# Three slots for gathered U rows instead of four, and five slots for the dense tiles of U and V instead of four

## The chip, the cores and the metric

The kernel runs on one core of one Trainium2 chip. The metric is the device time of one execution in microseconds; the median of three runs is compared. One further execution was taken by the hardware profiler, and every row shown here is from that one. All arithmetic is float32 (parts of the first projection use rounded operands).

## The reference, cut to what matters

One layer of a streaming encoder for 3 blocks of 128 tokens (block 0: the sample streams, blocks 1 and 2: the prompt). After two kinds of attention, an output projection and a layer norm comes the part that the change touches, a layer of single-neuron experts:

```python
q = x @ w_q                                   # 8 heads, two halves of 128
s1, i1 = top_k(q[half 0] @ subkeys[0], 16)    # 128 keys each
s2, i2 = top_k(q[half 1] @ subkeys[1], 16)
top, pos = top_k(s1[:, None] + s2[None, :], 16)
eidx = i1 * 128 + i2 at pos                   # 16 of 16384 experts for each head and token
g = softmax(top)
act = gelu(x . u_tab[eidx]) * g               # u_tab, v_tab: 16384 x 2048
y = sum over heads and picks of act * v_tab[eidx]
out = layer_norm(alpha * x + y)
```

## The kernel before

Blocks 0 and 2 of the program's numbering fetch their U rows by index, and block 2 its V rows too. Block 1's U products, and the V sums of blocks 0 and 1, are computed densely: all 16384 rows of U and of V pass through SBUF as 128 tiles of 128 experts each (1 MB a tile), and a matrix of gates that is zero for experts that were not picked does the choosing.

So there are two streams of 1 MB transfers:

- **Gathered rows.** `gather_u(i)` on GpSimd (POOL), line 580, fetches for each of 128 tokens the row of its pick `i % 16` in place `i // 16` (16 places of 16 picks, 256 gathers) into one of `U_SLOTS` slots. It waits for `u_dotted`, that is, until VectorE (DVE) has done the dot that last used the slot, `U_SLOTS` dots earlier. `dot(i)`, line 1599, is the product of that row with x1. `gather_v(j)`, line 595, fetches 128 V rows in the same way into 2 slots of its own (`V_SLOTS`), and for the last `LAST_ADDS` = 24 rows also into the U slots, which are free by then; `add_row(j)`, line 1660, adds them up on DVE.
- **Dense tiles.** `load_tile(t)`, line 452, is issued by SyncE (SP) into a ring of `RING` = 4 slots, when the tile four places earlier has been used (`tile_used`). TensorE (PE) uses U tiles at line 1255 and V tiles in `use_tile`, line 1278.

The order on each engine is written out by hand. On DVE the dots stand between the steps of the top-16 choices: `dots_and_choice(p, grp, j)` does two dots after each of eight consecutive steps of `choose(grp, j)`; the steps ahead of these (the top 16 of each half) and behind them have none. In order: place 0 with choice (0, 1); place 1 among the residual adds and the first layer norm of blocks 1 and 2; place 2 with choice (0, 2); place 3; place 4 with choice (0, 3); places 5, 6 and 7 with choices (1, 0), (1, 1) and (1, 2); then choice (1, 3) without dots and `weigh(7)` (line 1609). Only then can PE turn the picks of block 0 (`turn_picks(0)`, line 1226), which stands ahead of U tile `HOT_AT[0]` = 70. From there 8 tokens a tile are placed by one-hot matrices that DVE makes (`hot_token`) and PE multiplies (`place_token`, line 1238): tiles 70 to 85 for block 0 and 94 to 109 for block 1, with one dot for 8 tokens. ACT computes the gelu of a place (line 832) in order with its copies of the query (line 790), for which PE waits.

When PE has used U tile 128, the V tiles follow, and POOL, which has done U gathers 0 to `TOGETHER + U_SLOTS - 1`, begins to fetch V rows and the rest of the U rows in turn. At the end DVE adds the last V rows (the last few inside the layer norm, `last_row`), adds the dense sums (line 1670) and does the last layer norms.

Of the kernel before, what the change touches and what calls it, by code (L numbers as in the profile page):

```python
# [31 lines left out]
P = 128  # L32
# [13 lines left out]
K = 16  # L46
# [7 lines left out]
X_PARTS = 4  # L54
U_SLOTS = 4
V_SLOTS = 2
# [49 lines left out]
def build(nc, x_t, x_rows, w_heads, kd_cache, ks_cache, vd_cache, vs_cache, w_out, lam_vecs, subln,  # L106
          ln1, ln2, w_q, subkeys, peer_u, peer_v, u_tiles, y_out, kd_out, ks_out, v_out, a_kept, s_kept):
    ctx = ExitStack()
    with ctx:
# [3 lines left out]
        def sem(name):  # L113
            return ctx.enter_context(nc.semaphore(name))
# [80 lines left out]
        def v_place(j):  # L195

            if j < V_ALONE:
                return j % V_SLOTS, j // V_SLOTS + 1
            turn, at = divmod(j - V_ALONE, V_ROWS)
            if at < U_SLOTS:  # L200
                return V_SLOTS + at, PLACES * K // U_SLOTS + turn + 1
            return at - U_SLOTS, V_ALONE // V_SLOTS + turn + 1

# [11 lines left out]
        tile = [ln_rows[:, 0, :], ln_rows[:, 1, :], cache[:, 0:2, :].rearrange("p a n -> p (a n)"),  # L215
                  cache[:, 2:4, :].rearrange("p a n -> p (a n)")]

# [87 lines left out]
        ring_loaded = [sem(f"ring_loaded{i}") for i in range(RING)]  # L305
        tile_loaded = [sem(f"tile_loaded{i}") for i in range(RING)]
        a_loaded = [sem(f"a_loaded{i}") for i in range(A_SLOTS)]
# [52 lines left out]
        def _(sp):  # L360
# [89 lines left out]
            def load_tile(t):  # L450
                src = u_tiles[t] if t < TILES else peer_v[(t - TILES) * P:(t - TILES + 1) * P, :]
                sp.dma_start(tile[t % RING], src).then_inc(tile_loaded[t % RING], 16)

# [12 lines left out]
            load_tile(3)  # L466
            for t in range(RING, TILES):
                sp.wait_ge(tile_used, t - RING + 1)
                load_tile(t)
# [4 lines left out]
            for t in range(TILES):  # L474
                sp.wait_ge(tile_used, TILES + t - RING + 1)
                load_tile(TILES + t)
                c = t // A_CHUNK
                if t % A_CHUNK == A_CHUNK - 1 and 1 <= c < TILES // A_CHUNK - 1:
                    load_a(c + 1)
                if t == 40:  # L480
                    sp.dma_start(ln2_rows, ln2).then_inc(ln_loaded, 16)
# [9 lines left out]
        def _(pool):  # L491
# [84 lines left out]
            def gather_u(i):  # L576

                p, k = i // K, i % K
                pool.wait_ge(u_dotted, i + 1)
                pool.indirect_dma_start(  # L580
                    out=u_row[k % U_SLOTS], out_offset=None, in_=peer_u,
                    in_offset=bass.IndirectOffsetOnAxis(ap=idx_u[:, p % 2, k:k + 1], axis=0),
                ).then_inc(u_loaded[k % U_SLOTS], 16)

            def gather_v(j):

                q, k = j // K, j % K
                slot = v_place(j)[0]
                if j < V_ALONE:
                    pool.wait_ge(v_added, j + 1)  # L590
                elif j < V_ALONE + U_SLOTS:
                    pool.wait_ge(u_dotted, PLACES * K + j - V_ALONE + 1)
                else:
                    pool.wait_ge(v_added, j + 1 - U_SLOTS)
                pool.indirect_dma_start(  # L595
                    out=v_row[slot], out_offset=None, in_=peer_v,
                    in_offset=bass.IndirectOffsetOnAxis(ap=idx_v[:, q % 2, k:k + 1], axis=0),
                ).then_inc(v_loaded[slot], 16)
# [352 lines left out]
        def _(pe):  # L951
# [294 lines left out]
            for t in range(TILES):  # L1246
                for b in range(DENSE):
                    if t == HOT_AT[b]:
                        turn_picks(b)
                c = t // A_CHUNK  # L1250
                pe.wait_ge(tile_loaded[t % RING], (t // RING) * 16 + 16)
                if t % A_CHUNK == 0 and c >= S_BANKS:
                    pe.wait_ge(s_ready, c - S_BANKS + 1)
                for d in range(DT):
                    mm = pe.matmul(bank[3 + c % S_BANKS][:, t % A_CHUNK * P:(t % A_CHUNK + 1) * P],  # L1255
                                   tile[t % RING][:, d * P:(d + 1) * P], x1T_block1[:, d, :], start=(d == 0),
                                   stop=(d == DT - 1))
                mm.then_inc(tile_used, 1)
                for b in range(DENSE):
                    for n in tokens_after(b, t):  # L1260
                        place_token(b, n)
# [3 lines left out]
            def use_tile(t, blocks):  # L1265

                at = TILES + t
                if 0 in blocks:
                    pe.wait_ge(tile_loaded[at % RING], (at // RING) * 16 + 16)
                c = t // A_CHUNK  # L1270
# [5 lines left out]
                for b in blocks:  # L1276
                    for j in range(4):
                        mm = pe.matmul(bank[4 * b + j][:, :], coefs[b], tile[at % RING][:, j * 512:(j + 1) * 512],  # L1278
                                       start=(t == 0), stop=(t == TILES - 1), skip_group_check=True)
# [14 lines left out]
        def _(dve):  # L1294
# [297 lines left out]
            def dot(i):  # L1592

                p, k = i // K, i % K
                if k == 0 and p >= 2:
                    dve.wait_ge(gelu_ready, p - 1)
                slot = k % U_SLOTS
                dve.wait_ge(u_loaded[slot], (i // U_SLOTS) * 16 + 16)
# [228 lines left out]
```

## Time and profile before

| | us |
|---|---|
| median of 3 runs | 2554.8 (2553.94 to 2559.31) |
| the profiled execution, its own time | 2557.82 |
| its span in the profile | 2556.1 |
| PE busy in it | 2325.6 |
| DVE busy | 1468.8 |
| POOL busy | 642.0 |
| ACT busy | 379.9 |

The profiled execution is 3.0 us longer than the median. A busy PE is not a PE at its peak: its matmuls are pipelined and their ends are modelled. DMA transfers have no engine of their own in the table; the profile gives the share of the 16 DMA engines that is busy, and the time from the issue of a transfer to its landing.

### The profile page before, as it was taken

The page shows a single profiled execution, that of the slowest core. Times are in us where ns is not written, and L with a number is a line of the kernel's source. Part 1 is how long each engine was busy: PE and PEld are TensorE (multiplying, and loading weights), DVE is VectorE, ACT ScalarE, POOL GpSimd, SP SyncE. Part 2 cuts the span into 40 slices and gives each one's busy share as a digit, 9 for nine tenths or more (in the row PEclk, how much of TensorE's full clock was granted, in tenths as well). Part 3 has the DMA queues.
Part 4 walks back from the last instruction along what each step waited for, and adds up shares of the span by engine and source line. Part 5 has one row for each costly group of instructions (what it writes and reads, how often), then busy time and mean ns, then how long its engine had stood idle before and what let it go on. Part 6 is the DMA issues. An engine that isn't in the chain of part 4 may idle for free.

```text
span 2556.1 us, 29215 instructions
## 1 busy us (share of the span) xinstructions
PE 2325.6 (91%) x11802; PEld 1688.2 (66%) x11802; DVE 1468.8 (57%) x2342; ACT 379.9 (15%) x657; POOL 642.0 (25%) x470
## 2 busy tenths in 40 slices
PE   8999999988988948888799798999999999999991
PEld 8999999956734848787789798644444444444440
DVE  3333333343676777677699396254555555555558
ACT  3333333331102101000023131000000000000001
POOL 2000000000132343222203112233333434434332
PEclk9999999998998979999999899999999999999996
DMA  6443344365996999999999999999999999999995
GB/s 255 144 141 139 140 140 142 144 251 211 383 402 262 408 368 404 421 414 421 421 377 364 424 394 391 386 417 411 413 418 410 409 411 412 414 410 409 396 393 208
DMA packets 129924, 861.41 MB, mean 337 GB/s; under 512 B 14752, under 2 KB 14880, under 8 KB 33824
## 3 DMA queue, kind: packets, MB, share of 16 engines
q1 hardware_dynamic: 63360, 425.88, 42.0%
q0 software_dynamic: 56960, 408.97, 39.5%
q10 hardware_dynamic: 9504, 25.17, 2.5%
q8 instruction: 69, 1.13, 0.2%
q14 instruction: 31, 0.25, 0.0%
HBM read 833.75 MB, written 26.21 MB: 336 GB/s over the span
## 4 chain that ended last, share of the span: by engine, by line
DMA 43%; PE 34%; DVE 12%; issue 5%; POOL 4%; ACT 1%; DVEq 0%; SPq 0%; ACTq 0%; POOLq 0%
DMA scratch<-peer_v,idx_v 25%; DMA arena<-peer_u,idx_u 14%; PE bank L1255 7%; DVE scratch L1660 5%; PE bank L1097 4%; PE bank L975 4%; PE bank L976 3%; PE bank L979 3%; PE bank L1238 3%; POOL arena L580 2%; PE bank L997 2%; PE bank L993 2%; PE bank L994 2%; DMA cache<-u_tiles 2%; DMA arena<-peer_v,idx_v 1%
## 5 line engine op out<-in xcount | busy, mean ns | idle before, releaser
L1599 DVE CUSTOM_DVE_ANT_0 arena<-arena,x 128x2048 f32<-128x2048 f32 x256 | 584.7, 2292 | 211.7 <-DMA arena<-peer_u,idx_u 211.6
L580 POOL DMA_INDIRECT arena<-peer_u,idx_u x256 | 346.4, 1353 | 714.6 <-DVE dots L1599 673.2
L1660 DVE SCALAR_TENSOR_TENSOR scratch<-scratch,gate 128x2048 f32<-128x2048 f32 x112 | 263.3, 2351 | 379.2 <-DMA scratch<-peer_v,idx_v 378.8
L595 POOL DMA_INDIRECT scratch<-peer_v,idx_v x112 | 228.9, 2044 | 465.6 <-DVE scratch L1660 446.9
L1255 PE MATMUL bank<-scratch,cache 128*128 128x128 f32 x2048 | 250.4, 283 | 57.2 <-DMA cache<-u_tiles 57.2
L1255 PEld LDWEIGHTS bank<-scratch,cache 128*128 128x128 f32 x2048 | 241.9, 198 | 63.8 <-DMA cache<-u_tiles 63.7
L1255 PE MATMUL bank<-scratch,ln_rows 128*128 128x128 f32 x2048 | 241.0, 277 | 34.0 <-DMA ln_rows<-u_tiles 32.2
L1311 DVE TENSOR_TENSOR arena_rounded<-arena,w_high 128x1024 fp32r<-128x1024 f32 x96 | 114.5, 1230 | 266.4 <-ACT w_high L662 266.4
L1255 PEld LDWEIGHTS bank<-scratch,ln_rows 128*128 128x128 f32 x2048 | 233.1, 192 | 39.8 <-DMA ln_rows<-u_tiles 37.7
L1278 PE MATMUL bank<-ln_rows,scratch 128*128 128x512 f32 x512 | 230.1, 592 | 0.7 <-ACT scratch L840 0.7
L1278 PE MATMUL bank<-cache,scratch 128*128 128x512 f32 x512 | 230.0, 592 | 0.0
L1278 PE MATMUL bank<-cache,arena 128*128 128x512 f32 x512 | 230.0, 592 | 0.0
L1278 PE MATMUL bank<-ln_rows,arena 128*128 128x512 f32 x512 | 230.0, 592 | 0.0
L975 PE MATMUL bank<-x_high,w_high 128*128 128x384 f32 x512 | 178.2, 348 | 13.8 <-DVE arena_rounded L1305 11.2
L1278 PEld LDWEIGHTS bank<-ln_rows,scratch 128*128 128x128 f32 x512 | 97.2, 190 | 122.9 <-issue 122.0
L1278 PEld LDWEIGHTS bank<-ln_rows,arena 128*128 128x128 f32 x512 | 97.3, 190 | 122.5 <-issue 122.5
L1278 PEld LDWEIGHTS bank<-cache,scratch 128*128 128x128 f32 x512 | 97.3, 190 | 122.5 <-issue 122.5
L1278 PEld LDWEIGHTS bank<-cache,arena 128*128 128x128 f32 x512 | 97.3, 190 | 122.5 <-issue 122.5
L979 PE MATMUL bank<-x_high,arena_rounded 128*128 128x384 f32 x512 | 171.7, 335 | 0.0
L976 PE MATMUL bank<-arena_rounded,w_high 128*128 128x384 f32 x512 | 171.7, 335 | 0.0
L832 ACT ACTIVATE gelu<-dots 128x16 f32<-128x16 f32 x16 | 3.5, 217 | 1030.7 <-DVE dots L1599 861.6
L1097 PE MATMUL bank<-arena 128*128 128x512 f32 x256 | 115.2, 604 | 8.1 <-DVE x L1424 7.9
(210 smaller groups left out, 2875.5 us busy)
## 6 DMA issues: line engine op xcount, KB each, us to landing
ln_rows<-u_tiles SPq DMA_DIRECT2D x64, 1024.0 KB, 14.2
cache<-u_tiles SPq DMA_DIRECT2D x64, 1024.0 KB, 14.2
ln_rows<-peer_v SPq DMA_DIRECT2D x64, 1024.0 KB, 9.6
cache<-peer_v SPq DMA_DIRECT2D x64, 1024.0 KB, 9.1
arena<-w_heads SPq DMA_DIRECT2D x32, 1024.0 KB, 5.0
arena<-w_out SPq DMA_DIRECT2D x24, 1024.0 KB, 8.2
arena<-w_heads SPq DMA_DIRECT2D x8, 2048.0 KB, 8.6
arena<-w_q SPq DMA_DIRECT2D x16, 1024.0 KB, 8.7
```

Source lines behind the costliest of these rows:

```text
L580: pool.indirect_dma_start(out=u_row[k % U_SLOTS], out_offset=None, in_=peer_u, in_offset=bass.IndirectOffsetOnAxis(ap=idx_u[:, p % 2, k:k ...
L595: pool.indirect_dma_start(out=v_row[slot], out_offset=None, in_=peer_v, in_offset=bass.IndirectOffsetOnAxis(ap=idx_v[:, q % 2, k:k + 1], a ...
L975: pe.matmul(out, high, x_high[:, t, :], start=(t == 0), stop=False)
L976: mm = pe.matmul(out, high, x_low[:, t, :], start=False, stop=False)
L979: mm = pe.matmul(out, low, x_high[:, t, :], start=False, stop=(t == DT - 1))
L1097: mm = pe.matmul(out[:, :], mixedT[grp][:, ((g + 2) % 4) * 4 + e, i * P:(i + 1) * P], slot[:, e * 512:(e + 1) * 512], start=(g == 0 and e ...
L1238: pe.matmul(bank[1 + n // 4 % 2][:, n % 4 * P:(n % 4 + 1) * P], hot[:, slot, 0, :], hot[:, slot, 1, :], start=True, stop=True).then_inc(ho ...
L1255: mm = pe.matmul(bank[3 + c % S_BANKS][:, t % A_CHUNK * P:(t % A_CHUNK + 1) * P], tile[t % RING][:, d * P:(d + 1) * P], x1T_block1[:, d, : ...
L1278: mm = pe.matmul(bank[4 * b + j][:, :], coefs[b], tile[at % RING][:, j * 512:(j + 1) * 512], start=(t == 0), stop=(t == TILES - 1), skip_g ...
L1311: dve.tensor_tensor(w_low[:, u, :], w_units[:, u, :], w_high[:, u % HIGH_UNITS, :], ALU.subtract).then_inc(w_low_ready, 1)
L1599: dve.tensor_tensor_reduce(u_row[slot], u_row[slot], x1[:, 0 if p < H else 2, :], 1.0, 0.0, ALU.mult, ALU.add, dots[:, p % 2, k:k + 1]).th ...
L1660: dve.scalar_tensor_tensor(out=residual2, in0=v_row[slot], scalar=coef[:, GROUPS_DENSE + q, k:k + 1], in1=residual2, op0=ALU.mult, op1=ALU ...
```

## The change

The four U slots are `w_slot[0:4]` in the arena. The change keeps three of them for U rows and makes the fourth, `w_slot[3]`, the fifth slot of the tile ring; no memory is added. Gather and dot use slot `i % 3` instead of `k % 4`. The last V rows have 3 + 2 slots instead of 4 + 2. The count `RING` = 4 stays in force for the weights' ring and for the last four V tiles, which PE takes block by block.

```diff
-U_SLOTS = 4
+U_SLOTS = 3
+TILE_SLOTS = 5
...
         tile = [ln_rows[:, 0, :], ln_rows[:, 1, :], cache[:, 0:2, :].rearrange("p a n -> p (a n)"),
-                  cache[:, 2:4, :].rearrange("p a n -> p (a n)")]
+                  cache[:, 2:4, :].rearrange("p a n -> p (a n)"), w_slot[U_SLOTS]]
...
-                sp.dma_start(tile[t % RING], src).then_inc(tile_loaded[t % RING], 16)
+                sp.dma_start(tile[t % TILE_SLOTS], src).then_inc(tile_loaded[t % TILE_SLOTS], 16)
...
             load_tile(3)
-            for t in range(RING, TILES):
-                sp.wait_ge(tile_used, t - RING + 1)
+            load_tile(4)
+            for t in range(TILE_SLOTS, TILES):
+                sp.wait_ge(tile_used, t - TILE_SLOTS + 1)
                 load_tile(t)
...
             for t in range(TILES):
-                sp.wait_ge(tile_used, TILES + t - RING + 1)
+                sp.wait_ge(tile_used, TILES + t - TILE_SLOTS + 1)
                 load_tile(TILES + t)
                 c = t // A_CHUNK
                 if t % A_CHUNK == A_CHUNK - 1 and 1 <= c < TILES // A_CHUNK - 1:
+                    sp.wait_ge(tile_used, TILES + c * A_CHUNK)
                     load_a(c + 1)
...
-                    out=u_row[k % U_SLOTS], out_offset=None, in_=peer_u,
+                    out=u_row[i % U_SLOTS], out_offset=None, in_=peer_u,
...
                 elif j < V_ALONE + U_SLOTS:
-                    pool.wait_ge(u_dotted, PLACES * K + j - V_ALONE + 1)
+                    pool.wait_ge(u_dotted, PLACES * K + U_SLOTS)
...
-                slot = k % U_SLOTS
+                slot = i % U_SLOTS
                 dve.wait_ge(u_loaded[slot], (i // U_SLOTS) * 16 + 16)
```

On SP, at the start of the U tiles, a row is an issued transfer, `[waits ...]` the semaphore ahead of it, and xN that it stands N times; `ln_rows`, `cache` and `arena` hold the ring's slots. Before, and then with the change:

```order
L452 DMA cache<-u_tiles 128x2048 [waits key_scored_group1_head1,key_scored_group1_head0]
L452 DMA cache<-u_tiles 128x2048 [waits half_read_block0]
L452 DMA ln_rows<-u_tiles 128x2048 [waits tile_used] x2
L452 DMA cache<-u_tiles 128x2048 [waits tile_used] x2
```

```order
L453 DMA cache<-u_tiles 128x2048 [waits key_scored_group1_head1,key_scored_group1_head0]
L453 DMA cache<-u_tiles 128x2048 [waits half_read_block0]
L453 DMA arena<-u_tiles 128x2048
L453 DMA ln_rows<-u_tiles 128x2048 [waits tile_used] x2
L453 DMA cache<-u_tiles 128x2048 [waits tile_used] x2
L453 DMA arena<-u_tiles 128x2048 [waits tile_used]
```

A fifth tile is asked for before PE has used one. On POOL, at the place where it has done its U gathers of the U stage and waits for the V stage, before and then with the change:

```order
L580 DMA arena<-peer_u,idx_u 128x2048 [waits u_dotted] x7
L580 DMA arena<-peer_u,idx_u 128x2048 [waits u_dotted,idx_copied]
L580 DMA arena<-peer_u,idx_u 128x2048 [waits u_dotted] x3
L574 COPY idx_v<-expert 128x16 [waits s_spilled2,hot_ready,s_spilled1,gates_ready_blocks12,s_spilled0,tile_used]
```

```order
L583 DMA arena<-peer_u,idx_u 128x2048 [waits u_dotted] x7
L583 DMA arena<-peer_u,idx_u 128x2048 [waits u_dotted,idx_copied]
L583 DMA arena<-peer_u,idx_u 128x2048 [waits u_dotted] x2
L577 COPY idx_v<-expert 128x16 [waits s_spilled2,hot_ready,s_spilled1,gates_ready_blocks12,s_spilled0,tile_used]
```

One U gather less is done ahead of the V stage. Near POOL's end, before and then with the change:

```order
L580 DMA arena<-peer_u,idx_u 128x2048 [waits u_dotted]
L595 DMA scratch<-peer_v,idx_v 128x2048 [waits v_added] x7
L595 DMA arena<-peer_v,idx_v 128x2048 [waits u_dotted] x4
L595 DMA scratch<-peer_v,idx_v 128x2048 [waits v_added] x2
```

```order
L583 DMA arena<-peer_u,idx_u 128x2048 [waits u_dotted]
L598 DMA scratch<-peer_v,idx_v 128x2048 [waits v_added] x6
L598 DMA arena<-peer_v,idx_v 128x2048 [waits u_dotted] x3
L598 DMA scratch<-peer_v,idx_v 128x2048 [waits v_added] x2
```

The last U gather stands one V gather later, and three V gathers instead of four go into U slots at a time.

## Rows read from the trace of the kernel before

**Rows 1.** Busy time by stretch: span, engines, granted clock, DMA share, GB/s.
```profile
1050.00:1100.00 50.00, 38.33 (x320) 36.43 (x320) 31.53 (x61) 3.95 (x6) 9.90 (x9) 1.00 1.01 422
1350.00:1400.00 50.00, 50.00 (x417) 47.52 (x416) 50.00 (x159) 18.75 (x36) 17.17 (x9) 1.00 0.95 365
...
1415.00:1435.00 20.00, 6.93 (x38) 6.75 (x37) 4.69 (x5) 0.00 (x0) 1.80 (x2) 0.66 0.97 414
```

**Rows 2.** Chain that ended last, one place of dots: start, us, what.
```profile
1116.29 2.74 POOL arena L580
1119.34 19.40 DMA arena<-peer_u,idx_u
...
1178.57 2.18 issue
```

**Rows 3.** POOL's timeline over the same place: start, us, instruction [idle before, releaser].
```profile
1110.42 2.75 POOL L580 DMA_INDIRECT arena<-peer_u,idx_u  x1 [18.48 <-DVE dots L1599]
1113.47 0.94 POOL L580 DMA_INDIRECT arena<-peer_u,idx_u  x1 [0.30 <-issue]
...
1125.86 0.94 POOL L580 DMA_INDIRECT arena<-peer_u,idx_u  x1 [5.58 <-DVE dots L1599]
...
1181.10 1.68 POOL L580 DMA_INDIRECT arena<-peer_u,idx_u  x1 [4.00 <-DVE dots L1599]
```

**Rows 4.** U gathers of 1110 to 1111 us, first after a pause: issue to landing.
```profile
DMA to landing us min/median/max: 12.8/12.8/12.8
```

**Rows 5.** U gathers of 1130 to 1180 us, issue to landing.
```profile
L580 POOL DMA_INDIRECT arena<-peer_u,idx_u x10: 932/936/1298, 1130.8 to 1176.2; - x10
...
DMA to landing us min/median/max: 16.1/17.3/18.2
```

**Rows 6.** U gathers of 928 to 943 us, no tile in flight: issue to landing.
```profile
DMA to landing us min/median/max: 6.9/7.2/7.7
```

**Rows 7.** Waits of PE, 742 to 1455 us, and U tiles at 1600 us.
```profile
742.22 15.44 PE L1097 MATMUL bank<-arena 128*128 128x512 f32 x32 [7.89 <-DVE x L1424]
942.02 3.78 PE L1136 MATMUL bank<-cache 128*128 128x128 f32 x16 [34.22 <-ACT cache L790]
1307.75 0.44 PE L1226 MATMUL bank<-ident,scratch 128*128 128x128 f32 x2 [1.39 <-DVE gate L1609]
1428.98 6.54 PE L1255 MATMUL bank<-scratch,cache 128*128 128x128 f32 x32 [13.06 <-DMA cache<-u_tiles]
1449.28 3.84 PE L1255 MATMUL bank<-scratch,ln_rows 128*128 128x128 f32 x32 [0.19 <-DMA ln_rows<-u_tiles]
1454.72 3.84 PE L1255 MATMUL bank<-scratch,cache 128*128 128x128 f32 x32 [1.27 <-DMA cache<-u_tiles]
...
1605.07 3.84 PE L1255 MATMUL bank<-scratch,cache 128*128 128x128 f32 x32 [1.13 <-DMA cache<-u_tiles]
1610.04 7.41 PE L1255 MATMUL bank<-scratch,ln_rows 128*128 128x128 f32 x64 [1.13 <-DMA ln_rows<-u_tiles]
```

**Rows 8.** Dots on DVE, 836 to 941 us: xcount, first and last start; idle until.
```profile
L1599 DVE CUSTOM_DVE_ANT_0 arena<-arena,x x28: 2283/2293/2293, 836.5 to 938.9; 128x2048 f32<-128x2048 f32 x28
...
  DMA arena<-peer_u,idx_u: 33.7, 23
```

**Rows 9.** Dots on DVE, 949 to 1001 us, as in rows 8.
```profile
L1599 DVE CUSTOM_DVE_ANT_0 arena<-arena,x x16: 2273/2292/2357, 947.2 to 998.7; 128x2048 f32<-128x2048 f32 x16
```

**Rows 10.** DVE's timeline where the token stage of block 1 is near.
```profile
1444.91 2.29 DVE L1599 CUSTOM_DVE_ANT_0 arena<-arena,x 128x2048 f32<-128x2048 f32 x1 [3.10 <-DMA arena<-peer_u,idx_u]
```

**Rows 11.** U gathers and dots in the V stage, 1640 to 2430 us.
```profile
L1599 DVE CUSTOM_DVE_ANT_0 arena<-arena,x x79: 2283/2285/2289, 1643.5 to 2426.5; 128x2048 f32<-128x2048 f32 x79
...
DMA to landing us min/median/max: 9.7/13.4/18.6
```

**Rows 12.** The end: PE's last matmuls and DVE's last V row.
```profile
2497.45 7.03 PE L1278 MATMUL bank<-cache,arena 128*128 128x512 f32 x16
2528.71 2.35 DVE L1660 SCALAR_TENSOR_TENSOR scratch<-arena,gate,scratch 128x2048 f32<-128x2048 f32 x1
```

More of the change, by code:

```diff
@@ L200, in v_place @@
             if at < U_SLOTS:
-                return V_SLOTS + at, PLACES * K // U_SLOTS + turn + 1
+                return V_SLOTS + at, len(range(at, PLACES * K, U_SLOTS)) + turn + 1
             return at - U_SLOTS, V_ALONE // V_SLOTS + turn + 1
@@ L305, in build @@
         ring_loaded = [sem(f"ring_loaded{i}") for i in range(RING)]
-        tile_loaded = [sem(f"tile_loaded{i}") for i in range(RING)]
+        tile_loaded = [sem(f"tile_loaded{i}") for i in range(TILE_SLOTS)]
         a_loaded = [sem(f"a_loaded{i}") for i in range(A_SLOTS)]
@@ L580, in gather_u @@
                 pool.indirect_dma_start(
-                    out=u_row[k % U_SLOTS], out_offset=None, in_=peer_u,
+                    out=u_row[i % U_SLOTS], out_offset=None, in_=peer_u,
                     in_offset=bass.IndirectOffsetOnAxis(ap=idx_u[:, p % 2, k:k + 1], axis=0),
-                ).then_inc(u_loaded[k % U_SLOTS], 16)
+                ).then_inc(u_loaded[i % U_SLOTS], 16)
             def gather_v(j):
@@ L1250, in _ @@
                 c = t // A_CHUNK
-                pe.wait_ge(tile_loaded[t % RING], (t // RING) * 16 + 16)
+                pe.wait_ge(tile_loaded[t % TILE_SLOTS], (t // TILE_SLOTS) * 16 + 16)
                 if t % A_CHUNK == 0 and c >= S_BANKS:
@@ L1255, in _ @@
                     mm = pe.matmul(bank[3 + c % S_BANKS][:, t % A_CHUNK * P:(t % A_CHUNK + 1) * P],
-                                   tile[t % RING][:, d * P:(d + 1) * P], x1T_block1[:, d, :], start=(d == 0),
+                                   tile[t % TILE_SLOTS][:, d * P:(d + 1) * P], x1T_block1[:, d, :], start=(d == 0),
                                    stop=(d == DT - 1))
@@ L1268, in use_tile @@
                 if 0 in blocks:
-                    pe.wait_ge(tile_loaded[at % RING], (at // RING) * 16 + 16)
+                    pe.wait_ge(tile_loaded[at % TILE_SLOTS], (at // TILE_SLOTS) * 16 + 16)
                 c = t // A_CHUNK
@@ L1277, in use_tile @@
                     for j in range(4):
-                        mm = pe.matmul(bank[4 * b + j][:, :], coefs[b], tile[at % RING][:, j * 512:(j + 1) * 512],
+                        mm = pe.matmul(bank[4 * b + j][:, :], coefs[b], tile[at % TILE_SLOTS][:, j * 512:(j + 1) * 512],
                                        start=(t == 0), stop=(t == TILES - 1), skip_group_check=True)
```

## Prediction

> **What bounds the kernel now.** I read the busy times by stretch first, then the chain that ended last, then the timelines of POOL, PE and DVE where the chain turns. The reader is to see in [rows 1] that the DMA engines are full (share 1.01, 422 GB/s) while U tiles and gathers run together, and that PE is then not full: 38.33 of 50 us. In the token stage (1350 to 1400 us) PE and DVE both show 50.00 of 50.
>
> Full DMA engines suggest that only the sum of bytes counts, and that it makes no difference which stream owns a slot. The chain says otherwise. Over one place of 16 dots it goes from a POOL issue at 1116.29 us through U gathers (the first of them 19.40 us) to the last dot at 1178.57 [rows 2], so up to 1308 us the end is set by how soon DVE gets its rows. PE confirms it at three places [rows 7]: at 742 us it had waited 7.89 us for DVE's residual add, at 942 us 34.22 us for ACT's copy, which stands behind a gelu that waits for the last dot of place 3, and at 1307.75 us 1.39 us for `weigh(7)`, ahead of tile 70. The tile stream arrives at tile 70 hardly sooner than DVE does; it is the balance of the two that the change shifts.
>
> **How a slot turns.** [Rows 3] show one place. After a pause of 18.48 us the slots are full, so four dots follow fast (issues at 1110.42 and 1113.47, and at 1116.29 and 1119.34 by [rows 2]). The fifth dot needs the gather issued at 1110.42, and frees its slot at 1125.86. The next eleven issues, up to 1181.10, come every 55.24 / 11 = 5.02 us, and [rows 5] agree: (1176.2 - 1130.8) / 9 = 5.04. A MB is 1.05e6 bytes, at 422 GB/s 2.5 us; 5.0 us are two of them, a gather and a tile in turn.
>
> A slot's turn that stands behind no other gather took 1125.86 - 1110.42 = 15.4 us (12.8 of it until the landing, [rows 4]), with a POOL instruction of 2.75 us instead of the usual 0.94; with the usual one, 13.6 us. Three slots at 5.02 us allow 15.1 us, so three suffice for the steady pace, with 1.5 us to spare. With four the surplus shows as queueing (17.3 us to the landing, [rows 5]). What is lost is the fourth row in store when a pause ends.
>
 The paces above agree, but with four slots on either side they don't prove it.
>
> **The change, part by part**, in us against the profiled execution.
>
> *Places 5, 6 and 7* (1017 to 1270 us), each ahead of a pause that fills all slots. With three slots the fourth dot comes where the fifth came (issue 1125.86 instead of 1119.34), and twelve waits of 5.02 us follow instead of eleven: the last is 5.0 later. Behind it stand choices and `weigh(7)`, which don't shrink. 3 x 5.0 = +15. Below that I see no room; if every turn took 15.4 us, twelve intervals of 5.15 add 1.5 each: up to +20.
>
> *Places 2 and 3* (836.5 to 938.9 us): 27 intervals of 3.79 us, 23 of 28 dots waiting, 33.7 us [rows 8]. Weights take only a part of the DMA here. Slots were full before this stretch and again after the end of choice (0, 2), so one interval is lost twice: 2 x 3.8 = 7.6. The pace is also near what three slots can do. With no tile in flight a landing takes 7.2 us [rows 6], the turn with dot (2.3) and semaphores (0.3) 9.8, or 3.3 a dot; beside tiles it is 13.6 / 3 = 4.5. The mean, 3.9, is 0.1 above today's pace; I take 1.4 for it. Together +9; bounds: 3.8 (one interval), and 3.8 + 27 x 0.7 = 23.
>
> The same page (Anatomy of one DMA, SWDGE) gives about 2.0 us plus the bytes at 436 GB/s, here 4.4 us, where the row has 7.2; by it the turn would be 7.0 us, 2.3 a dot, the 1.4 us fall away, and the sum is 27 instead of 28. I go by the row.
>
> *Place 4* (947.2 to 998.7 us, [rows 9]): one interval again, 3.3 us without tiles, 5.0 beside them, for the tiles begin in its midst. +5; bounds 3.3 and 8 (both).
>
> *Places 0 and 1* (up to 742 us). No pause comes ahead of them; the first three gathers are issued together, the fourth has a turn to spare. +1; bounds 0 and one interval, 5. After 742 us PE's residual groups cover dots up to 799 us, as DVE waits for PE there; that cover stays.
>
> *Tile 70.* DVE is then 1 + 9 + 5 + 15 = 30 us late, and PE, with its ring full, waits some 20 us or more instead of 1.39. After the wait of 13.06 us at 1428.98 a tile took 6.54 us instead of 3.84 [rows 7], the granted clock in that stretch being 0.66 [rows 1], a mean of time at 2.4 and at 1.2 GHz. One such tile costs 2.7, and the token stage has no slack to take it back. +3; bounds 0 and 6.
>
> *The fifth tile slot.* While PE waits it has nothing more to fetch. It pays where PE runs out of tiles afterwards. Tile 94 would land as tile 93 did, 1449.28 instead of 1454.72; but block 1's tokens also need the dot that began at 1444.91 [rows 10], now an interval later, ended at 1452.2, behind which DVE goes straight on. So -2; bounds -5.4 and 0. After the tokens the tiles come every 1610.04 - 1605.07 = 4.97 us, until PE goes on at its own 3.7. One tile less to wait for: -4; bounds -5 and 0.
>
> *V stage.* A dot comes every 783 / 78 = 10 us, a U gather lands in 13.4 us, 18.6 at most [rows 11]; three ahead are 30 us. What the chain waits for there are V rows in their own two slots, which stay. The U gather that moves into this stage (2.5 us of DMA) stands against a V tile fetched before it. 0. The extra wait ahead of the gate loads falls together with that of the next tile: `TILES + 4c` uses both times. 0.
>
> *The last V rows* have five slots instead of six; the row added at 2528.71 stands on a DVE that is busy to the end, and PE ended at 2504.5 [rows 12]. +1; bounds 0 and 5.
>
> Sum: 1 + 9 + 5 + 15 + 3 - 2 - 4 + 1 = +28. On the profiled execution's own 2557.8 us that is 2586; the median is 3.0 lower, so **2583 us**. With all terms at their ends +12 to +67; since they don't fall together, +15 to +42 is the range of this case alone, 2570 to 2597.
>
> **Rivals.** *The fifth tile slot wins.* If DVE's delay at `weigh(7)` were absorbed (pauses that shrink, a gather pace that gains when fewer wait), what is left is the gain at tile 94 and after the tokens, 5.4 + 5.0: 2544 us. For it: PE has only 38.33 of 50 us in the U stage [rows 1], and waited for DVE only 1.39 us at tile 70. It decides from a delay at tile 70 of under 10 us. Against it, the three pauses alone give 15. 6 in 100.
>
> *The two cancel*: the delay before tile 70 is some 10 us and the ring gives it back; 2550 to 2560 us. Place 5 to 7 would have to lose one interval, not three. 5 in 100.
>
> *Shares go by transfers in flight.* Then three gathers beside five tiles get 3/8 of the DMA instead of half: 2.5 x 8 / 3 = 6.7 us a dot instead of 5.0. Over 3 x 12 intervals that is 61 more, 2644 us. For it: the lone gather beside a full tile ring took 12.8 us [rows 4]; half of the DMA would make 7.2 - 2.5 + 5.0 = 9.7, plus 1.8 of POOL's. A fifth would make 17 before POOL's part, so the row lies nearer to halves. 8 in 100.
>
> **How the numbers follow.** Forecast 81 in 100. A measurement here tells about 0.2%, 5 us, from no change. The forecast's case and that of the shares are slower: 0.89; same 0.05; faster 0.06. The range 2556 to 2608 us takes in nearly all of the forecast's case and the upper half of the cancelling one, 8 in 10.
>
> **What would show it.** After each pause before tile 70 three fast POOL issues, then a gap, then 5.0 us; landings near 12 us instead of 17.3 with the same pace; `turn_picks(0)` at about 1335 to 1340 us and PE's wait for DVE there over 15 us; in the U stage before it fewer PE waits for tiles; from there to the end a stretch about 5 us shorter than the 1248 us of before. I am wrong if the gather pace rises towards 6.7 us, if PE reaches tile 70 after DVE, or if V rows come late at the end.

## The result, and the profile after

The changed kernel takes 2587.55 us (median of 4 runs, 2586.0 to 2592.35), the kernel before, on the same chip, 2554.37 (4 runs, 2551.82 to 2559.31): ratio 1.0128, interval 1.0107 to 1.0149. It is slower by 33 us. The profiled execution took 2592.35 us, its span is 2590.7, so span stands against span with +34.6.

The page's group of the dots, before and then after (x256 is the number of instructions; behind it stand busy us, mean ns of one, idle us before them and what ended most of that):

```profile
L1599 DVE CUSTOM_DVE_ANT_0 arena<-arena,x 128x2048 f32<-128x2048 f32 x256 | 584.7, 2292 | 211.7 <-DMA arena<-peer_u,idx_u 211.6
L1602 DVE CUSTOM_DVE_ANT_0 arena<-arena,x 128x2048 f32<-128x2048 f32 x256 | 584.3, 2286 | 272.8 <-DMA arena<-peer_u,idx_u 272.4
```

The dots themselves take as long as before; DVE waits 272 us for their rows instead of 212, 61 us more, while the span grows by 34.6. POOL's timeline over one place of dots (place 6) answers to [rows 3]: start, us, instruction, idle before and releaser.

```profile
1141.77 2.75 POOL L583 DMA_INDIRECT arena<-peer_u,idx_u  x1 [18.48 <-DVE dots L1602]
1144.82 0.94 POOL L583 DMA_INDIRECT arena<-peer_u,idx_u  x1 [0.30 <-issue]
1147.64 0.94 POOL L583 DMA_INDIRECT arena<-peer_u,idx_u  x1 [1.88 <-DVE dots L1602]
1155.88 0.94 POOL L583 DMA_INDIRECT arena<-peer_u,idx_u  x1 [7.31 <-DVE dots L1602]
...
1216.88 1.68 POOL L583 DMA_INDIRECT arena<-peer_u,idx_u  x1 [2.53 <-DVE dots L1602]
1237.07 2.75 POOL L583 DMA_INDIRECT arena<-peer_u,idx_u  x1 [18.51 <-DVE dots L1602]
```

Three issues follow fast after the pause, not four; then comes a gap (1155.88 - 1147.64 = 8.2 us from one issue to the next), and twelve intervals of (1216.88 - 1155.88) / 12 = 5.08 us instead of eleven of 5.02. From this pause's end to the next one's it is 95.3 us (1237.07 - 1141.77), before 90.9 (1201.29 - 1110.42): one place costs 4.4 us more. The gathers of 1155 to 1213 us (xcount: min/median/max ns of the POOL instruction, first and last start) landed after:

```profile
L583 POOL DMA_INDIRECT arena<-peer_u,idx_u x11: 936/937/1067, 1155.9 to 1207.5; - x11
...
DMA to landing us min/median/max: 11.9/12.3/13.6
```

They take 12.3 us instead of 17.3 [rows 5], at the same pace. The DMA engines are as full as in [rows 1]:

```profile
1100.00:1150.00 50.00, 41.32 (x355) 39.98 (x355) 37.89 (x101) 3.77 (x6) 10.28 (x8) 1.00 1.01 421
```

The dots of places 2 and 3, of place 4, and of places 5 to 7, as in [rows 8, 9]; the last group has to be held against the same group of before, shown behind it:

```profile
L1602 DVE CUSTOM_DVE_ANT_0 arena<-arena,x x28: 2271/2292/2295, 841.3 to 953.3; 128x2048 f32<-128x2048 f32 x28
...
L1602 DVE CUSTOM_DVE_ANT_0 arena<-arena,x x16: 2270/2292/2293, 961.5 to 1024.4; 128x2048 f32<-128x2048 f32 x16
...
L1602 DVE CUSTOM_DVE_ANT_0 arena<-arena,x x48: 2272/2291/2293, 1042.7 to 1309.7; 128x2048 f32<-128x2048 f32 x48
```

```profile
L1599 DVE CUSTOM_DVE_ANT_0 arena<-arena,x x48: 2273/2292/2294, 1016.9 to 1268.3; 128x2048 f32<-128x2048 f32 x48
```

The last dot of place 3 begins 14.4 us later than before, that of place 4 25.7, that of place 7 41.4. PE's timeline where it waits, answering to [rows 7]:

```profile
956.34 3.78 PE L1139 MATMUL bank<-cache 128*128 128x128 f32 x16 [47.63 <-ACT cache L793]
1312.86 5.39 PE L1258 MATMUL bank<-scratch,cache 128*128 128x128 f32 x32 [14.15 <-ACT scratch L843]
1349.16 0.69 PE L1229 MATMUL bank<-ident,scratch 128*128 128x128 f32 x2 [27.34 <-DVE gate L1612]
1490.58 0.38 PE L1229 MATMUL bank<-ident,scratch 128*128 128x128 f32 x2
1650.94 7.41 PE L1258 MATMUL bank<-scratch,ln_rows 128*128 128x128 f32 x64 [0.77 <-DMA ln_rows<-u_tiles]
1662.61 3.70 PE L1281 MATMUL bank<-cache,scratch 128*128 128x512 f32 x8 [0.69 <-ACT scratch L843]
```

`turn_picks(0)` (now line 1229) comes at 1349.16 instead of 1307.75, after 27.34 us of waiting for the gates; `turn_picks(1)`, ahead of tile 94, at 1490.58 instead of 1452.95; the V stage (line 1281) at 1662.61 instead of 1625.28. The wait of 14.15 us for ACT stands two tiles ahead of the one for DVE; without it PE would have waited for DVE so much longer, since DVE's gates came no sooner.

So the delay is +41.4 at tile 70, +37.6 at tile 94, +37.3 at the V stage, +34.6 at the end. The time is lost before tile 70, and 7 us come back. Of the signs that the prediction named, the fast issues, the gap, the pace and the landings are there; `turn_picks(0)` is 9 us later than the 1335 to 1340 us named; before it PE waits less for U tiles (50.3 us in 43 waits from 940 us on, before 61.4 in 49); and from it to the end it is 1241.5 us instead of 1248.4, 6.8 less where 5 were named.

### The profile page after: what moved, and what is told of

Read it like the earlier page. It is cut to its first block, busy times and chain, and to the rows that moved or that the text cites. A ratio compares the mean times of both kernels' runs of the same rounds, so it can differ in the third digit from the quotient of the medians.

```text
span 2590.7 us, 29215 instructions
## 1 busy us (share of the span) xinstructions
PE 2322.9 (90%) x11802; PEld 1686.9 (65%) x11802; DVE 1469.3 (57%) x2342; ACT 379.8 (15%) x657; POOL 622.6 (24%) x470
## 3 DMA queue, kind: packets, MB, share of 16 engines
q1 hardware_dynamic: 63360, 425.88, 41.3%
## 4 chain that ended last, share of the span: by engine, by line
DMA 43%; PE 33%; DVE 14%; issue 6%; POOL 2%; ACT 1%; DVEq 0%; SPq 0%; ACTq 0%; POOLq 0%
DMA scratch<-peer_v,idx_v 25%; DMA arena<-peer_u,idx_u 15%; PE bank L1258 6%; DVE scratch L1663 5%; PE bank L1100 4%; PE bank L978 4%; PE bank L979 3%; PE bank L982 3%; PE bank L1241 3%; DVE arena L1602 2%; PE bank L1000 2%; PE bank L996 2%; PE bank L997 2%; DMA arena<-peer_v,idx_v 2%; DMA arena<-u_tiles 1%
## 5 line engine op out<-in xcount | busy, mean ns | idle before, releaser
L583 POOL DMA_INDIRECT arena<-peer_u,idx_u x256 | 317.3, 1240 | 773.7 <-DVE dots L1602 736.8
L1314 DVE TENSOR_TENSOR arena_rounded<-arena,w_high 128x1024 fp32r<-128x1024 f32 x96 | 114.3, 1229 | 266.7 <-ACT w_high L665 266.7
L1258 PE MATMUL bank<-scratch,ln_rows 128*128 128x128 f32 x1664 | 200.7, 281 | 38.9 <-DMA ln_rows<-u_tiles 37.0
L1258 PE MATMUL bank<-scratch,cache 128*128 128x128 f32 x1632 | 192.7, 278 | 40.2 <-DMA cache<-u_tiles 26.1
L1258 PEld LDWEIGHTS bank<-scratch,ln_rows 128*128 128x128 f32 x1664 | 194.6, 196 | 43.4 <-DMA ln_rows<-u_tiles 41.4
L1258 PEld LDWEIGHTS bank<-scratch,cache 128*128 128x128 f32 x1632 | 187.1, 193 | 44.0 <-DMA cache<-u_tiles 29.7
L978 PE MATMUL bank<-x_high,w_high 128*128 128x384 f32 x512 | 178.5, 349 | 13.6 <-DVE arena_rounded L1308 11.3
L1281 PE MATMUL bank<-cache,scratch 128*128 128x512 f32 x408 | 183.3, 592 | 0.7 <-ACT scratch L843 0.7
L1281 PE MATMUL bank<-ln_rows,arena 128*128 128x512 f32 x408 | 183.4, 592 | 0.0
L1281 PE MATMUL bank<-ln_rows,scratch 128*128 128x512 f32 x408 | 183.4, 592 | 0.0
L1281 PE MATMUL bank<-cache,arena 128*128 128x512 f32 x408 | 183.2, 592 | 0.0
L1281 PEld LDWEIGHTS bank<-cache,scratch 128*128 128x128 f32 x408 | 77.4, 190 | 98.0 <-issue 97.1
## 6 DMA issues: line engine op xcount, KB each, us to landing
arena<-u_tiles SPq DMA_DIRECT2D x25, 1024.0 KB, 15.7
```

The source lines that it names most:

```text
L583: pool.indirect_dma_start(out=u_row[i % U_SLOTS], out_offset=None, in_=peer_u, in_offset=bass.IndirectOffsetOnAxis(ap=idx_u[:, p % 2, k:k ...
L978: pe.matmul(out, high, x_high[:, t, :], start=(t == 0), stop=False)
L1281: mm = pe.matmul(bank[4 * b + j][:, :], coefs[b], tile[at % TILE_SLOTS][:, j * 512:(j + 1) * 512], start=(t == 0), stop=(t == TILES - 1), ...
L1314: dve.tensor_tensor(w_low[:, u, :], w_units[:, u, :], w_high[:, u % HIGH_UNITS, :], ALU.subtract).then_inc(w_low_ready, 1)
```

## The experiments

`U_SLOTS` and `TILE_SLOTS` are swapped back one at a time, then a slot more is taken away, then two ways of paying for the delay are tried, then a 2 x 2 on the pauses. Each edit is against the changed kernel unless it says otherwise. The table gives the measured times; below it, each run by itself. A ratio is against the kernel before as it ran beside that kernel, with medians of 2557.05 us (the next four rows under the change), 2554.39 (the three spread kernels after these) and 2554.56 (the last two), so ratios compare better than medians do. "At tile 70" is the start of `turn_picks(0)` (with the tokens from tile 76 it stands ahead of that tile); dots 80 to 127 are places 5 to 7, first start to last start; both are from the one profiled execution of each kernel.

| slots U + tiles | edit | median us | ratio (interval) | dots 80 to 127 | at tile 70 |
|---|---|---|---|---|---|
| 4 + 4 | before | 2554.37 | 1 | 251.4 | 1307.8 |
| 3 + 5 | the change | 2587.55 | 1.0128 (1.0107 to 1.0149) | 267.0 | 1349.2 |
| 3 + 4 | one slot empty | 2592.31 | 1.0146 (1.0116 to 1.0176) | 264.4 | 1342.3 |
| 4 + 3 | | 2576.22 | 1.0082 (1.0062 to 1.0102) | 248.4 | 1316.9 |
| 2 + 5 | | 2697.14 | 1.0553 (1.0526 to 1.0581) | 297.6 | 1444.3 |
| 3 + 5 | tokens from tile 76 | 2565.32 | 1.0041 (1.0025 to 1.0058) | 267.0 | 1341.9 |
| 4 + 4 | dots spread, places 5 to 7 | 2557.38 | 1.0011 (0.9997 to 1.0026) | 238.8 | 1313.2 |
| 3 + 5 | the same | 2561.55 | 1.0025 (1.0004 to 1.0045) | 241.0 | 1328.8 |
| 3 + 5 | dots spread, places 2 and 4 to 7 | 2556.07 | 1.0005 (0.9989 to 1.0021) | 242.4 | 1320.7 |
| 4 + 4 | the same | 2555.70 | 1.0000 (0.9987 to 1.0014) | 242.0 | 1309.0 |
| 4 + 4 | dots spread, places 2 and 4 | 2549.71 | 0.9976 (0.9965 to 0.9986) | 251.7 | 1302.0 |

**u3_ring4: the fifth tile slot left empty.**

```diff
-TILE_SLOTS = 5
+TILE_SLOTS = 4
...
-            load_tile(4)
```

> Three U slots, but the tile ring stays at four (the freed slot is left empty): the loss alone. Store theory (a slot less is a row less in store at each pause of DVE; queues share the DMA equally): tile 70's gate at 1349 us as with the change, a gather pace of 5.0 us; the 5.6 us won at tile 94 and about 2.7 us in the V stage are missing, so about 2595 us, 8 above the changed kernel. Rival, shares by transfers in flight: the gathers now stand against four tiles and not five, so dots come faster than in the changed kernel, tile 70's gate is 10 us or more earlier and the time is below 2587 us. Rival, the ring is worth nothing: 2587 us.

PE's wait for DVE at tile 70 is nearly the same, 26.25 us against 27.34, at a time 6.9 us earlier than with five slots:

```profile
1342.28 0.69 PE L1228 MATMUL bank<-ident,scratch 128*128 128x128 f32 x2 [26.25 <-DVE gate L1611]
1489.31 0.38 PE L1228 MATMUL bank<-ident,scratch 128*128 128x128 f32 x2
```

From the one row to the other it is 147.0 us; with five slots 141.4 (1490.58 - 1349.16). The difference, 5.6 us, is what the fifth slot pays. Ahead of it the fifth slot costs some: dots 80 to 127 take 264.4 us without it and 267.0 with it. The medians are 4.8 us apart, 8 expected, and the intervals of the two ratios overlap. The rival of the shares wanted a time below 2587 us; the kernel took 2592.31. The loss belongs to the slot taken from the U rows, and the fifth tile slot is worth little.

**u4_ring3: the U rows keep four slots, the tiles have three.**

```diff
-U_SLOTS = 3
-TILE_SLOTS = 5
+U_SLOTS = 4
+TILE_SLOTS = 3
```

(The load of the slots that are gone is dropped, and the last three V tiles are taken block by block.)

> Four U slots and a tile ring of three (the last three V tiles instead of the last four are taken block by block): the ring alone, a step to the other side. Store theory: the dots of places 5 to 7 and tile 70's gate stay at 1308 us within 3 us, gathers 5.0 us apart; PE loses one tile's place at tile 94 (about 5.6 us) and up to 5 us after the tokens, 2560 to 2566 us. Shares by transfers in flight: 4 gathers against 3 tiles take 4/7, 4.4 us a dot instead of 5.0, so the last dot of place 7 is 20 us or more earlier than 1268 us, and tiles 5.8 us apart, PE reaching tile 70 some 50 us late: about 2600 us.

The time is 10 us above the expected range. The dots are as expected, 3 us faster than before. It is PE that is late, and it no longer waits for DVE at tile 70:

```profile
1316.85 0.38 PE L1227 MATMUL bank<-ident,scratch 128*128 128x128 f32 x2
1437.97 6.52 PE L1256 MATMUL bank<-scratch,cache 128*128 128x128 f32 x32 [13.35 <-DMA cache<-u_tiles]
1466.43 0.38 PE L1227 MATMUL bank<-ident,scratch 128*128 128x128 f32 x2
```

It is 9.1 us late at tile 70, 13.5 at tile 94, 17.7 at the V stage (1642.99 against 1625.28). The fourth tile slot is worth some 19 us of span (2574.8 against 2556.1), the fifth about 5.

**u2_ring5: two slots for U rows.**

```diff
-U_SLOTS = 3
+U_SLOTS = 2
```

> Two U slots and a tile ring of five: the dose of the suspected loss. Store theory with a turn of 13.6 to 15.4 us for a slot that stands behind no other gather: two slots no longer hold the steady pace, a dot every 6.8 to 7.7 us instead of 5.0 in places 5 to 7, about 30 us more a place than before, and about 4.9 us instead of 3.8 in places 2 to 4; about 2715 us. Shares by transfers in flight: 2 against 5 is 2/7 of the DMA, 8.8 us a dot or more, over 2750 us. If the loss were one row in store a pause and nothing else, 2620 us.

The turn of a slot beside tiles is what was forecast. POOL's timeline, three issues in a row; with two slots the third goes into the slot of the first, so it is one turn:

```profile
1238.56 0.94 POOL L583 DMA_INDIRECT arena<-peer_u,idx_u  x1 [10.54 <-DVE dots L1602]
1243.53 0.94 POOL L583 DMA_INDIRECT arena<-peer_u,idx_u  x1 [4.03 <-DVE dots L1602]
1251.57 0.94 POOL L583 DMA_INDIRECT arena<-peer_u,idx_u  x1 [7.10 <-DVE dots L1602]
```

1251.57 - 1238.56 = 13.0 us, where the prediction had 13.6. Without a tile in flight it is 8.0 (1281.54 to 1289.50), with a landing of:

```profile
DMA to landing us min/median/max: 5.4/5.5/6.0
```

The whole is 18 us faster than the 2715 us expected. Places 5 to 7 take 46.2 us more than before (some 15 each), not 30 each: PE often stands still then (115.2 us waiting for ACT's copies out of PSUM, which stand behind late gelus), no tile is fetched, and the dots come every 4.0 us. While both streams run a dot comes every 13.0 / 2 = 6.5 us.

**u3_ring5_hot76: the change, with the tokens of blocks 0 and 1 six tiles later.**

```diff
-HOT_AT = (70, 94)
+HOT_AT = (76, 100)
```

> The changed kernel with the token stages six tiles later (HOT_AT 76 and 100 instead of 70 and 94). Store theory: DVE's delay stays (gate of block 0 at 1349 us), but PE, which waited 27.3 us for it with tiles at hand, now does six tiles in that time, so most of it comes back: 22 to 27 us, 2560 to 2566 us. Rival, the sum of bytes at a full DMA sets the time and the wait at tile 70 only shows it: the six tiles are late elsewhere, no change from 2587 us.

```profile
1341.88 0.69 PE L1229 MATMUL bank<-ident,scratch 128*128 128x128 f32 x2 [5.84 <-DVE gate L1612]
```

DVE is nearly as late as in the changed kernel (its gates come at 1341.9 instead of 1349.2, before at 1307.8), but PE has six more tiles to do ahead of it and waits 5.84 us instead of 27.34. The kernel is 22 us faster than the changed one, and 21.5 us of waiting are gone: two thirds of the loss were PE's idle time at one place of the program. What the later tokens would do to the kernel before wasn't run; it had only 1.39 us of this wait to lose.

**u4_ring4_spread and u3_ring5_spread: the pauses taken away, with four slots and with three.** The three pauses stand ahead of places 5, 6 and 7, where DVE does the first steps of a choice without a dot. The edit lets dots follow these steps too: one dot after each step, two after the fourth:

```diff
-                    if rows and fill:
+                    if rows:
...
+                steps = [1, 1, 1, 2] + [1] * 9 if p in (5, 6, 7) else [0, 0, 0] + [2] * 8
...
-                        upto = K if every else min(at[0] + 2, K)
+                        upto = K if every else min(at[0] + steps.pop(0), K)
```

The first kernel has it on before's slots, the second on the changed kernel's.

> The kernel before (four U slots, four tile slots) with the dots of places 5, 6 and 7 spread over all steps of choices (1, 0) to (1, 2), so that DVE has no stretch of 18 us without dots there. Store theory: the dot chain then runs at the DMA pace of 5.02 us throughout, the last dot of place 7 about 20 us earlier than 1268 us and the gate of tile 70 ready near 1285 us, but PE gets to tile 70 only with its tiles at 1306 us as before, since the DMA is full; 2545 to 2557 us. It is the base for the next run. If the pauses were no place of loss for DVE, tile 70's gate would stay at 1308 us.

> The changed kernel with the same spread of the dots of places 5, 6 and 7. Store theory: without pauses a fourth row in store is worth nothing, so the time from the first dot of place 5 to the last of place 7 is the same as in the run before this within 3 us (with the pauses it was 267.0 against 251.4 us), tile 70's gate is at about 1310 us instead of 1349, and PE, which had 27.3 us to wait, waits little; 2555 to 2562 us, 25 us or more below the changed kernel. Rival, three slots can't hold the pace beside tiles, pause or not: the difference to the run before stays at 15 us over these places, and the time is 2570 us or more.

The dots of places 5 to 7, four slots and then three:

```profile
L1601 DVE CUSTOM_DVE_ANT_0 arena<-arena,x x48: 2271/2292/2294, 1005.5 to 1244.3; 128x2048 f32<-128x2048 f32 x48
```

```profile
L1602 DVE CUSTOM_DVE_ANT_0 arena<-arena,x x48: 2267/2292/2294, 1030.0 to 1271.0; 128x2048 f32<-128x2048 f32 x48
...
  DMA arena<-peer_u,idx_u: 55.5, 36
```

From first to last start it is 238.8 us against 241.0, and DVE waits 55.5 us for rows in it with three slots, 53.3 with four. With no pauses the slot that is gone costs 2.2 us over three places, with them 15.6 (251.4 against 267.0). The mean interval is nearly the same with four slots (238.8 / 47 = 5.08 us) and with three (241.0 / 47 = 5.13). That is the test of the mechanism for these places: beside a tile stream a slot counts once for each pause, as a row in store, and hardly in the flow. But four slots gain nothing by it in time, because PE then comes to tile 70 at 1313.21 without waiting for DVE, held up by its tiles (69.7 us of waiting for them from 940 us on, before 61.4): rows that flow without a pause take their half of the DMA without a pause too.

With three slots PE comes to tile 70 at 1328.8, and doesn't wait for DVE either, which began the dot after its gates at 1305.2. PE is late there because it began late: it waited 46.2 us for ACT's copy ahead of its tile stage, with four slots 34.4, since that copy stands behind the last dot of place 3. Most of these 15.6 us come back behind tile 70 (the spans are 3.4 us apart).

**u3_ring5_spread_all and u4_ring4_spread_all: the same in places 2 and 4 as well.**

```diff
+                steps = [1, 1, 1, 2] + [1] * 9 if p in (2, 4, 5, 6, 7) else [0, 0, 0] + [2] * 8
```

> The changed kernel with the spread also at places 2 and 4. Store theory: the delay that these places had (27.1 us at the end of place 4 against before) shrinks by one interval for each of the two pauses taken away, 3.8 and 3.3 us at least, up to 12; 2545 to 2560 us. If the delay there comes from the turn of a slot without tiles in flight (pace, not pause), it shrinks by less than 4 us and the time is that of the run before this.

> The kernel before (four and four slots) with the dots of places 2, 4, 5, 6 and 7 spread over all steps of their choices: the base for the three-slot run with the same spread, and a try at a kernel faster than both. Store theory: of the delay of three slots at the end of place 4 (1013.7 against this run's) no more is left than the slower turn without tiles in flight, 5 to 12 us; this run's dot 79 starts near 990 to 998 us. PE gets its query copy (which waits for the last dot of place 3) a few us earlier, 935 to 942 us, and as the tile stream now sets tile 70 it starts and ends earlier by as much: 2545 to 2554 us. If the full DMA eats the earlier start, 2554 to 2558 us.

Both come out at the time of before (2556.07 and 2555.70). The last dot of place 4 begins at 1013.7 with three slots and at 991.2 with four: 22.5 us are lost ahead of place 5 even without pauses, far more than the 5 to 12 expected; with pauses it was 25.7. The last dot of place 3 is 11.8 us apart in the two kernels (946.9 and 935.1), with pauses 14.4. So what was too small in the prediction's terms for places 2 to 4 isn't the pauses. The kernel with four slots has its expected second case: dots that come earlier leave PE 68.3 us of waiting for tiles instead of 61.4, and nothing is won.

With DVE 22.5 us late there, the three slots still give the same time. Neither kernel waits for DVE at tile 70; PE comes there 11.7 us later with three slots (1320.7 against 1309.0), is 5.9 late at tile 94 (1459.4 against 1453.5), 3.2 at the V stage (1629.25 against 1626.08), and its span is 0.6 us shorter. The gain from tile 70 to tile 94, 5.8 us, is as large as that of the fifth slot above, 5.6.

**u4_ring4_spread24: before's slots, and the dots spread in places 2 and 4 alone**, where the tile stream isn't there yet or just begins.

> The kernel before with the spread at places 2 and 4 alone; places 5, 6 and 7 keep their pauses, in which the tiles have the DMA for themselves. Store theory: dots 63 and 79 start as in the run before this, PE's tile stage starts up to 5 us earlier, and the dot chain of places 5 to 7 takes 251 us as before; 2545 to 2554 us, with DVE and the tile stream near each other at tile 70. No gain if the pauses of places 2 and 4 cost nothing before: 2554 us.

2549.71 us, ratio 0.9976 (0.9965 to 0.9986), the one version that beats both kernels, the kernel before (2554.56 beside it) by 4.9 us. DVE ends place 7 at 1258.8 instead of 1268.3, and PE goes through `turn_picks(0)` at 1302.02 with no wait:

```profile
1302.02 0.38 PE L1228 MATMUL bank<-ident,scratch 128*128 128x128 f32 x2
```

Two conditions meet here: the dots of places 2 to 4 are done earlier (the last of place 4 begins at 992.0 instead of 998.7), mostly before the tiles begin, and the pauses ahead of places 5 to 7, in which tiles have the DMA for themselves, stay. With these pauses gone as well, the gain is gone (2555.70).

## Why the prediction was right

The forecast of 2583 us is 4.6 under the measured 2587.55, and its direction held for its reasons: up to tile 70 the end is set by when DVE gets its rows. The sum was +28 and became +34.6; its terms are off in both directions. Part of the nearness is luck: up to tile 70 the terms gave +30 and it was +41.3, behind it they gave -2 and it was -6.8, and the second miss makes up for some of the first.

| term | forecast | measured | from |
|---|---|---|---|
| places 0 and 1 | +1 | +0.8 | dot 0 and dot 31 |
| places 2 and 3 | +9 | +13.6 | last start 953.3 against 938.9, less 0.8 |
| place 4 | +5 | +11.3 | 1024.4 against 998.7, less 14.4 |
| places 5 to 7 | +15 | +15.6 | 267.0 - 251.4 |
| tile 70, clock | +3 | +1.8 | u3_ring4 against before, both with four tile slots: 147.0 - 145.2 |
| tile 94, fifth slot | -2 | -5.6 | 141.4 - 147.0 |
| after the tokens, fifth slot | -4 | -0.3 | +37.3 less +37.6 |
| V stage | 0 | -0.1 | last dot 2463.69 against 2426.54, +37.2, less +37.3 |
| last V rows | +1 | -2.6 | +34.6 less +37.2 |

*Places 5 to 7.* The term is right in each step: three fast issues, the gap, one interval more, landings of 12.3 us. The kernels with and without pauses show that the pauses are the cause. The size is met by two things, though: the U slot alone costs 13.0 us (264.4 - 251.4), and the fifth tile slot, for which the prediction had nothing here, 2.6 more.

*The shares of the DMA.* The pace is 5.02 and 5.08 us a dot with four slots against four and three against five, 5.08 and 5.13 without pauses, and dots 80 to 127 take 248.4 us with four against three: the rival by transfers in flight (6.7 us) is out. That is what the page "DMA: Bandwidth & Descriptors" of the Trainium skill (Queues, rings and completion order) says of queues that are served in turn, and these runs, with unlike counts on either side, bear it out. A small rest remains: each tile slot more goes with about 3 us more for places 5 to 7 (248.4, 251.4; 264.4, 267.0). In favour of this rival the prediction held the lone gather's 12.8 us against 9.7 plus 1.8, where the 9.7 are worked out from 7.2 us that already hold a slow POOL instruction. From the 5.5 us of u2_ring5 halves give 5.5 + 2.5 + 1.8 = 9.8, so 3.0 us of the 12.8 are unexplained and not 1.3.

*Places 2 to 4, the step that was sized too small.* The prediction counted one interval for each pause and 0.1 us a dot for the turn. Two things are larger. The first is the turn of a slot where dots follow one another closely. Four of POOL's issues in place 3 of the changed kernel, the fourth into the slot of the first:

```profile
931.84 2.98 POOL L583 DMA_INDIRECT arena<-peer_u,idx_u  x1 [2.17 <-DVE dots L1602]
935.12 2.24 POOL L583 DMA_INDIRECT arena<-peer_u,idx_u  x1 [0.30 <-issue]
937.67 0.93 POOL L583 DMA_INDIRECT arena<-peer_u,idx_u  x1 [0.30 <-issue]
942.01 2.96 POOL L583 DMA_INDIRECT arena<-peer_u,idx_u  x1 [3.41 <-DVE dots L1602]
```

The turn is 942.01 - 931.84 = 10.2 us, 3.4 a dot. Before, with four slots, the same stretch had issues at 931.38, 934.71, 937.20, 939.66 and 942.34, a dot every 2.7 us. The size of the turn was forecast well (9.8 us, 3.3 a dot); what was wrong was to hold it against the mean pace of 3.79 us. That mean also holds intervals of 5 us and more beside the weights, so it says little of the stretches in which rows come every 2.7 us. (The prediction's 7.2 us to the landing, taken from [rows 6], includes such a slow POOL instruction; the sum by the SWDGE formula of the page "DMA: Bandwidth & Descriptors" of the Trainium skill, 1.4 us less, would have been further off.)

The second is the moment at which the tiles begin in place 4 (SP issues the first three from 990.26 us). POOL's and DVE's timelines there:

```profile
991.29 2.75 POOL L583 DMA_INDIRECT arena<-peer_u,idx_u  x1 [2.16 <-DVE dots L1602]
994.34 2.47 POOL L583 DMA_INDIRECT arena<-peer_u,idx_u  x1 [0.30 <-issue]
997.12 0.94 POOL L583 DMA_INDIRECT arena<-peer_u,idx_u  x1 [0.30 <-issue]
1006.58 0.94 POOL L583 DMA_INDIRECT arena<-peer_u,idx_u  x1 [8.53 <-DVE dots L1602]
```

```profile
993.71 2.29 DVE L1602 CUSTOM_DVE_ANT_0 arena<-arena,x 128x2048 f32<-128x2048 f32 x1 [0.30 <-DMA arena<-peer_u,idx_u]
...
1004.01 2.29 DVE L1602 CUSTOM_DVE_ANT_0 arena<-arena,x 128x2048 f32<-128x2048 f32 x1 [8.00 <-DMA arena<-peer_u,idx_u]
```

The gather issued at 991.29 needs 12.7 us, and the rows of the other two slots are used up before it lands: two dots stand 10.3 us apart, where with four slots they stand 5.0 apart (988.73, 993.69, 998.66). This is one more interval at a moment without a pause; with all places spread it is there too, 9.6 us between two dots. Part of the +11.3 is chance, though: the kernels with three U slots and no edit ahead of place 5 begin it at 1042.7 (the change), 1035.4 (tokens from tile 76) and 1038.4 (3 + 4). The measured size of places 0 to 4 is thus 18 to 26 us against the 15 forecast for places 0 to 4 (before began place 5 at 1016.9). How much of it falls to each of the two isn't separated.

*The fifth slot.* At tile 94 it gave more than forecast, 5.6 us by the run with 3 + 4 slots, where I had let DVE's lateness eat half of it. After the tokens it gave nothing, where 4 us were expected. PE got its tiles at the pace of the DMA until 1650.94 us, then three at once, and before until 1610.04 and then four [rows 7]: the ring fills only when the U gathers end, and their end had moved with everything else. I had taken the time at which the gathers end as fixed. In place of two gains there was one.

*The end.* The last V rows took 2.6 us less, where I had 1 more. The number of rows added after the last dot is 26 in both, so it isn't that one is missing. DVE waits less for them to land (14.7 + 12.1 us, before 15.7 + 13.9), which is about the difference; why they are nearer in time stays open.

*What the view left out.* The prediction asked what makes DVE late, and took PE's wait at tile 70 as given by it. That 22 of the 33 us come back when the same lateness meets PE six tiles further on (2565.32) is a part of the explanation which it doesn't have. And it named ACT's copy ahead of the tile stage, the other way in which a late dot delays PE, without a term for it: PE waited 47.63 us for it instead of 34.22, which the longer wait at tile 70 hides in the changed kernel and the spread kernels show.

## What to carry to other kernels

When two full streams share the DMA, count a stream's buffers in two parts: those that the steady pace needs (the turn of a slot divided by the interval, here 13.0 / 5.0 = 2.6, so three), and those that are rows in store, of which one fewer costs about one interval for every pause of the consumer. A start of the other stream cost one as well, the one time that it happens here. Count the turn in each stretch by itself: where rows came every 2.7 us, three slots were too few for the pace. So beside a full tile stream the pauses decide the price of a slot: spread them, or move the place that waits, before giving memory to either side. An engine that is late costs only what the next engine stands idle for: look at where it waits, and whether something else can be put there.

## What the runs showed of the hardware

- POOL's gather instruction takes 0.94 us between dots, and 2.2 to 3.0 us when it begins while a dot runs: of the rows of 931 to 942 us above, those of 2.98, 2.24 and 2.96 us end 0.8 us after the end of the dot beside them (934.01, 936.55 and 944.16), and that of 0.93 us stands between two dots. In the token stage of the changed kernel, beside dots and one-hot instructions without a gap, one took 9.27:

```profile
1570.12 9.27 POOL L583 DMA_INDIRECT arena<-peer_u,idx_u  x1 [2.35 <-DVE dots L1602]
```

  The page "DMA: Bandwidth & Descriptors" of the Trainium skill (SWDGE vs HWDGE vs iDMA) says that VectorE in its 2-port perf mode locks GpSimd out of the SBUF state in which it writes descriptors. The rows agree in that POOL is held up; whether the dots run in that mode no run here shows. For this kernel it means that a slot's turn is longer just where the rows are used fastest.
- A gather of 1 MB with no tile beside it lands in 5.5 us where POOL's instruction takes 0.93 or 0.94 us, not 7.2 (u2_ring5 above, and the gather issued at 818.95 us before, alone in flight); beside a full tile stream the first after a pause takes 11.4 to 12.8 us, with an instruction of 2.75 us. Less the 1.8 us of that, it is 9.6 to 11.0 us, where halves alone would give 5.5 + 2.5 = 8.0 (an estimate from these rows). Where the rest comes from stays open.
- A U tile right after a wait of 14.15 us took PE 5.39 us instead of 3.84 (1312.86 above); the granted clock over it was 0.69, a mean of its two levels, 2.4 and 1.2 GHz. The wait costs more than its own length.
